# Final norm of a two-block transformer kernel: one stage that takes each token tile through load, square, root, multiply and store

**Trace summary.** How to read it: one execution, slowest core, us unless ns; L and a number is a source line. 1 busy time by engine, 2 the same in 40 slices (tenths; PEclk the granted TensorE clock), 3 DMA queues, 4 the chain that set the end, 5 groups by cost and what they waited for, 6 DMA issues and landing times. The chain is left out here.

```text
span 4072.6 us, 54269 instructions
## 1 busy us (share of the span) xinstructions
PE 3456.4 (85%) x18170; PEld 2550.5 (63%) x18170; DVE 2749.4 (68%) x4367; ACT 2019.7 (50%) x3303; POOL 527.7 (13%) x365
## 2 busy tenths in 40 slices
PE   7994798688846998999489999789989992999994
PEld 3442467566634865567368888669546682888883
DVE  1695664599975246564689999641756637899995
ACT  0571362166643245454167777531655531777774
POOL 0001300055552000000001111110010000011110
PEclk9997799799977999999689999899999995999997
DMA  2100002365543110002289999631100033999996
GB/s 93 58 1 17 1 1 95 138 263 220 190 147 142 47 28 22 27 1 99 109 301 390 386 383 383 255 107 32 28 22 27 9 123 125 358 382 383 383 383 232
DMA packets 122140, 650.36 MB, mean 160 GB/s; under 512 B 14048, under 2 KB 22624, under 8 KB 69984
## 3 DMA queue, kind: packets, MB, share of 16 engines
q1 hardware_dynamic: 101504, 573.48, 36.3%
q0 software_dynamic: 15984, 58.20, 5.0%
q10 hardware_dynamic: 4464, 16.25, 1.0%
HBM read 585.50 MB, written 62.39 MB: 159 GB/s over the span
## 5 line engine op out<-in xcount | busy, mean ns | idle before, releaser
L3282 DVE TENSOR_TENSOR low_ring<-mix,high_ring 128x2048 fp32r<-128x2048 f32 x256 | 577.0, 2286 | 41.3 <-ACT high_ring L3231 41.3
L3231 ACT ACTIVATE high_ring<-mix 128x2048 fp32r<-128x2048 f32 x256 | 477.9, 1937 | 130.7 <-PEq L125 130.7
L3172 PE MATMUL ps<-high_ring,x_high 128*128 128x512 f32 x1024 | 411.2, 402 | 14.7 <-DVE low_ring L3282 7.4
L3174 PE MATMUL ps<-high_ring,x_low 128*128 128x512 f32 x1024 | 401.8, 392 | 0.0
L3173 PE MATMUL ps<-low_ring,x_high 128*128 128x512 f32 x1024 | 401.4, 392 | 0.0
L3282 DVE TENSOR_TENSOR low_ring<-more_raw,high_ring 128x2048 fp32r<-128x2048 f32 x128 | 290.3, 2288 | 29.8 <-ACT high_ring L3231 29.8
L3231 ACT ACTIVATE high_ring<-more_raw 128x2048 fp32r<-128x2048 f32 x128 | 246.8, 1928 | 0.0
L3172 PEld LDWEIGHTS ps<-high_ring,x_high 128*128 128x128 f32 x1024 | 193.6, 189 | 78.5 <-DVE low_ring L3282 20.2
L3174 PEld LDWEIGHTS ps<-high_ring,x_low 128*128 128x128 f32 x1024 | 193.5, 189 | 41.8
L3173 PEld LDWEIGHTS ps<-low_ring,x_high 128*128 128x128 f32 x1024 | 193.9, 189 | 38.2
L3172 PE MATMUL ps<-high_ring,h_high 128*128 128x512 f32 x512 | 205.2, 401 | 0.0
(11 more groups left out here) (486 smaller groups left out, 8205.4 us busy)
## 6 DMA issues: line engine op xcount, KB each, us to landing
mix<-in_expert_units SPq DMA_DIRECT2D x256, 1024.0 KB, 8.2
more_raw<-in_expert_units SPq DMA_DIRECT2D x128, 1024.0 KB, 8.7
raw_experts<-in_expert_units SPq DMA_DIRECT2D x16, 3072.0 KB, 11.3
expert_out<-out ACTq DMA_DIRECT2D x31, 512.0 KB, 11.1
mix<-in_w_turned SPq DMA_DIRECT2D x20, 512.0 KB, 4.0
feats<-residual SPq DMA_DIRECT2D x16, 512.0 KB, 7.0
qk_tail<-in_w_out SPq DMA_DIRECT2D x8, 1024.0 KB, 8.1
mix<-residual SPq DMA_DIRECT2D x16, 512.0 KB, 3.4
```

Source lines behind the costliest of these rows:

```text
L3172: nc.tensor.matmul(ps[:, bank, :], left_high, high, start=first, stop=False)
L3174: return nc.tensor.matmul(ps[:, bank, :], left_low, high, start=False, stop=final)
L3231: nc.scalar.activation(w_high[:, n % RING, :], raw[n % RAW_UNITS], ACT.Copy).then_inc(high_ready, 1)
L3282: nc.vector.tensor_tensor(w_low[:, n % RING, :], raw[n % RAW_UNITS], w_high[:, n % RING, :].bitcast(F32), ALU.subtract).then_inc(low_ready, 1)
```

**Timings so far.**

| what | value |
|---|---|
| three runs | 4071.19, 4081.08 and 4084.65 us |
| median | 4081.08 us |
| the profiled execution's own time | 4074.7 us |
| its span | 4072.6 us |
| busy share: PE, DVE, ACT, POOL | 85%, 68%, 50%, 13% |
| last addition to the residual issued | 4023.60 us |
| first load of the final norm issued (the weight) | 4034.90 us |
| 4060 to 4073 us | DVE busy 8.38 us, DMA engines 0.81 |

**Task.**

```python
def rms_norm(x, g):
    x32 = x.astype(jnp.float32)
    y = x32 * lax.rsqrt(jnp.mean(x32 * x32, axis=-1, keepdims=True) + RMS_EPS)
    return (y * g.astype(jnp.float32)).astype(x.dtype)

def second_block(x, ..., final_norm):
    h = x
    for l in range(DEPTH_2):
        ...
        h = h + expert_choice_ffn(rms_norm(h, ffn_norm[l]), ...)
    return rms_norm(h, final_norm)
```

**Patch.** The final norm becomes one stage. Rows are loaded in eight transfers of one tile each, the weight behind the first. ScalarE takes the root of a tile right after the square of the next one. VectorE computes mean and reciprocal for one tile at a time, and one instruction multiplies the tile by its root and by the weight into a new buffer, `final_out`, from which the tile is stored.

```diff
-        root_mean_squares(book, rows, [(0, D)], RMS_EPS, stats, junk, source=A["residual_rows"],
-                          meanwhile=[(gain[:, :], A["final_norm"].broadcast_to([P, D]))])
-        with Stage(book, "scaled", "stored") as (block, scaled, stored):
-            @block.vector
-            def _(dve):
-                for t in range(T):
-                    nc.vector.tensor_tensor(rows[:, t, :], rows[:, t, :], gain[:, :], ALU.mult).then_inc(scaled, 1)
+        out = sb(ctx, "final_out", [P, T, D])
...
             @block.sync
             def _(sp):
                 for t in range(T):
+                    sp.dma_start(rows[:, t, :], A["residual_rows"][:, t, :]).then_inc(row_in[t], 16)
+                    if t == 0:
+                        sp.dma_start(gain[:, :], A["final_norm"].broadcast_to([P, D])).then_inc(gain_in, 16)
+                for t in range(T):
                     sp.wait_ge(scaled, t + 1)
-                    sp.dma_start(A["out"][tile(t), :], rows[:, t, :]).then_inc(stored, 16)
+                    sp.dma_start(A["out"][tile(t), :], out[:, t, :]).then_inc(stored, 16)
 
                 sp.wait_ge(stored, 16 * T)
+
+            @block.scalar
+            def _(act):
+                def square_root(t):
+                    act.wait_ge(means, t + 1)
+                    nc.scalar.activation(root[:, t:t + 1], ss[:, t:t + 1], ACT.Sqrt).then_inc(roots, 1)
+
+                for t in range(T):
+                    act.wait_ge(row_in[t], 16)
+                    if t >= 2:
+                        act.wait_ge(squares, t - 1)
+                    nc.scalar.activation(junk[:, t % 2, :], rows[:, t, :], ACT.Square,
+                                         accum_out=ss[:, t:t + 1]).then_inc(squares, 1)
+                    if t >= 1:
+                        square_root(t - 1)
+                square_root(T - 1)
+
+            @block.vector
+            def _(dve):
+                def scale(t):
+                    one = slice(t, t + 1)
+                    dve.wait_ge(roots, t + 1)
+                    nc.vector.reciprocal(root[:, one], root[:, one]).then_inc(inverses, 1)
+                    dve.wait_ge(inverses, t + 1)
+                    nc.vector.scalar_tensor_tensor(out=out[:, t, :], in0=rows[:, t, :], scalar=root[:, one],
+                                                   in1=gain[:, :], op0=ALU.mult, op1=ALU.mult).then_inc(scaled, 1)
+
+                dve.wait_ge(gain_in, 16)
+                for t in range(T):
+                    dve.wait_ge(row_in[t], 16)
+                    dve.wait_ge(squares, t + 1)
+                    nc.vector.tensor_scalar(ss[:, t:t + 1], ss[:, t:t + 1], 1.0 / D, RMS_EPS, ALU.mult, ALU.add)\
+                        .then_inc(means, 1)
+                    if t >= 1:
+                        scale(t - 1)
+                scale(T - 1)
```

More of the change, by code:

```diff
@@ L3561, in finish_two @@
     nc = book.nc
+    ss, root = stats[:, 0, 0:T], stats[:, 1, 0:T]
     with ExitStack() as ctx:
@@ L3565, in finish_two @@
         junk = sb(ctx, "junk_f", [P, 2, D])
-        root_mean_squares(book, rows, [(0, D)], RMS_EPS, stats, junk, source=A["residual_rows"],
-                          meanwhile=[(gain[:, :], A["final_norm"].broadcast_to([P, D]))])
-        with Stage(book, "scaled", "stored") as (block, scaled, stored):
-            @block.vector
-            def _(dve):
-                for t in range(T):
-                    nc.vector.tensor_tensor(rows[:, t, :], rows[:, t, :], gain[:, :], ALU.mult).then_inc(scaled, 1)
+        out = sb(ctx, "final_out", [P, T, D])
+        row_sems = [f"row{t}_in" for t in range(T)]
+        with Stage(book, *row_sems, "gain_in", "squares", "means", "roots", "inverses", "scaled", "stored") as (
+                block, *sems):
+            row_in = sems[:T]
+            gain_in, squares, means, roots, inverses, scaled, stored = sems[T:]
             @block.sync
```

**Estimate beforehand.** The tail, ending in the last store, was taken to bound the kernel. The last multiply would end near 4058.6 instead of 4068.38 us, with 4.2 us still following; 9.8 us off the 4081.08 us median gave 4071 us, between 4064 and 4078.

**Outcome.** New time over old: 0.9968, so close to no change.

The changed kernel takes 4061.93 us in the median of six runs (4060.41 to 4065.05), beside 4077.61 us for the kernel before in six runs (4071.14 to 4084.65). The ratio is 0.9968, with a 95% interval from 0.9958 to 0.9978: 13.0 us less, between 9.0 and 17.1. The two medians alone lie 15.7 us apart (0.9962), which is within that interval.

What follows compares the result with a forecast made beforehand.

Steps and rivals of the forecast that it cites:

- the wait for all squares: Final norm: multiplies no longer wait until every tile is squared, near 4051.7 us, but run while later tiles come in.
- the separate pass of 5.39 us: Final norm on VectorE: multiplying all tiles by the root, 0.75 us per tile, goes as both multiplies become one instruction.
- a stage boundary: Final norm: the boundary of 0.3 us between its stages goes.
- one table load: ScalarE in the final norm: Square and Sqrt in turn need one table load per stage, 1.28 us.
- the rival of a load at every switch: Every Square/Sqrt switch loads a table, 2.57 us per tile on ScalarE, kernel about 4085 us; slower verdict 0.03.
- the first root: Final norm on ScalarE: first tile's root near 4044.5 us, after row 1 near 4041.7, its square and the table load.
- a tile's time on VectorE: Final norm: mean 0.17, reciprocal 0.20, fused multiply 1.285, waits 0.1, about 1.75 us per tile; eight take 14.0 us.
- the tail: End of the final norm: the same 4.2 us follow the last multiply as before.
- VectorE as the pace: Final norm after the first root: VectorE sets the pace; loads and ScalarE, about 1.3 and 1.5 us per tile, keep ahead.

Runs made afterwards that it cites:

- the run without the weight: Changed kernel with the multiply by the weight left out and the weight not loaded either; stage 24.7 us, median 4061.75 us, ratio 0.9970.

**Why the prediction was right in its direction and short in its size.**

**The main cause.** The time fell by 13.0 us (ratio 0.9968, interval 0.9958 to 0.9978) because the final norm no longer runs as load, then arithmetic, then store. Counted from the issue of its first load to the end, it took 37.70 us before and 25.27 after. Before, the 16 DMA engines moved nothing for 11.5 us between the last load and the first store; after, they are busy without that gap until 1.6 us before the end, at 404 to 418 GB/s from 4041 us on. From the landing of the last load to that of the first store it took 13.65 us before and 1.29 after, which is the 12.4 us. Two parts of the change share the gain: with the two multiplies joined alone the stage took 32.5 us (5.2 less), with the tiles overlapped alone 30.3 us (7.4 less). 5.2 + 7.4 = 12.6, and both together gave 12.4.

**Right: what goes.** The prediction took away the wait for all squares, the separate pass of 5.39 us and a stage boundary, and left squares and bytes where they were. The run with the multiplies joined alone bears out the pass: eight joined multiplies took 9.65 us where 5.39 and 9.17 stood.

**Right: one table load.** Square and Sqrt in turn were expected to need one table load in the stage, as in an earlier norm of the same kernel. The stage shows one, of 1.28 us, over eight squares and eight roots in turn, so the rival of a load at every switch, with its 4085 us, did not come. The Trainium skill, page "ScalarE: Activation LUTs", section "Table sets: the hidden batching unit", says that tables are loaded as named sets and not per function; the trace agrees, as two functions went on with the one load.

**Right, nearly: the first root.** It was put 9.6 us behind the first load and is ready 9.8 us behind it (4045.37 - 4035.53).

**Wrong in size: a tile's time on VectorE.** The prediction gave each tile 1.75 us, adding mean, reciprocal, multiply and waits, and so 14.0 us for eight. The multiplies start 1.45 us apart, and from the first reciprocal to the end of the last multiply it is 11.6 us. The small operations do not stand behind the long one: the mean of one tile starts 0.09 us before the multiply of another ends, and the reciprocal starts 0.06 us after the mean. The Trainium skill, page "VectorE: DVE Perf Modes", section "The DRAIN you can't avoid", says that a next operation that is not held back starts before the one ahead has drained; this trace agrees, with 1.45 us where the three durations add up to 1.58. With the tail of 3.8 us in place of 4.2, this makes the stage 25.3 us instead of the 27.9 that the prediction's sum gives, and a saving of 12.4 us instead of 9.8.

**Wrong in mechanism: VectorE as the pace.** The prediction held that loads keep ahead and VectorE sets the end. With the multiply by the weight left out, so that a tile takes 0.75 us of multiply instead of 1.285, the last multiply came 3.1 us earlier after the first load and the stage ended only 0.2 us earlier, at 25.1 us; the stores waited up to 6.3 us for their landing instead of 4.7. The DMA engines set the end of the changed stage. The loads are all issued in the first 4.6 us and land in the order of their issue, and the stores land behind all of them: the last load lands 14.8 us after the first issue and the last store 10.1 us later, with the short multiply 14.7 and 10.1. That a sum over VectorE, with its measured times, still gives the measured 25.3 us is luck, as the two paces lie close together: a tile of 0.524 MB takes 1.26 us at 417 GB/s, a tile on VectorE 1.45 us, and the landing time of the stores falls from 4.7 us for the first to 3.4 us for the last, where a store with nothing ahead of it takes 2.6. So only 0.8 us of queue were left at the end, and the wrong pace cost the sum little. With two multiplies per tile VectorE does set the pace: 2.18 us per tile, DMA engines busy for 0.60 of the time, stores landing after 2.6 us. The Trainium skill, page "DMA: Bandwidth & Descriptors", section "Where 436 GB/s comes from", puts the ceiling of the 16 ports at 435 GB/s. The 417 GB/s at a busy share of 1.02 agree with a stream close to that. The same section of the Trainium skill says that for transfers between HBM and SBUF the limit of HBM, about 358 GB/s, binds. The 417 GB/s measured here lie above it, and the measurement decides.

**The time and the range.** 4071 us were forecast, with 4064 to 4078, and the median is 4061.93, 2 us below that range. About 2.6 us of the 9 us are the stage's, as above. The rest is the starting point: 9.8 us were taken from a median of 4081.08 us over three runs, while the median before was 4077.61 us over six runs and 4074.53 over the thirty that were timed beside the experiments, since the start of the stage moves by several us between executions. The likeliest verdict given was no change within 0.3%; the measured 0.32%, with an interval from 0.22 to 0.42%, lies on that line. From the 4081.08 us that the prediction started from, the measured ratio would give 4068 us, inside its range.

**What to carry to other kernels.**

A stage that loads, computes and stores has a floor in its transfers: look for a stretch in which the DMA engines move nothing between the last load and the first store, as that stretch is what the overlap can give back, and shorter arithmetic gives no more once it is closed. To find what sets the pace of an overlapped stage, read how long its stores take to land: here 2.6 us and constant went with two multiplies per tile, where VectorE was the slow one, and 3.4 us and more with a stage that its transfers held up. A change of some 10 us behind 4,000 us of varying length is better read from the stage's own start than from the medians.

**What the runs showed of the hardware.**

- Loads of 0.5 MB, issued from one queue, landed in the order of their issue and the stores behind all of them, mostly 1.2 to 1.3 us apart. The first store landed 1.3 us behind the last load, and the stream stayed at 417 GB/s over the change from loads to stores, as fast as the loads alone before (391 to 420 GB/s in windows of 2 us).
- The DMA engines' busy share does not tell how much they move: 0.96 went with 286 GB/s at the start of the changed stage and 0.97 with 293 GB/s in the middle of the run without the weight, against 1.02 with 417. What slows them there was not found; a transfer near the start took 2.5 to 2.8 us in place of 1.3 with the weight's load and without it.
- A column operation on VectorE (128x1, 0.15 us) between two long multiplies adds about half of its duration to the pace: two of them made 1.45 us of 1.285.
